# GpSimd makes no low parts at the end; accumulations in four banks, gates in pairs of heads, merge and output projection in quarters

### What does this kernel compute?

```python
def hybrid_layer(xn, ...):
    proj = jnp.einsum('bsd,dc->bsc', xn, w_in)
    q_n, kv_n, g_n, z_n, qkv_d, z_d, mg = jnp.split(proj, offs, axis=-1)
    ...
    o_nsa = o_nsa.reshape(B, S, NSA_WIDTH) * jax.nn.silu(z_n)      # gate, 8 heads of 64
    ...
    o_dil = o_dil.reshape(B, S, DIL_WIDTH) * jax.nn.silu(z_d)
    mg = jax.nn.sigmoid(mg.reshape(B, S, 2, D_MODEL))
    merged = (mg[:, :, 0] * jnp.einsum('bsc,cd->bsd', o_nsa, w_br_nsa)
              + mg[:, :, 1] * jnp.einsum('bsc,cd->bsd', o_dil, w_br_dil))
    return jnp.einsum('bsd,de->bse', merged, w_out)

h = h + hybrid_layer(rmsnorm(h, norm_g), ...)
return rmsnorm(h, final_g)
```

### Which lines change?

GpSimd's five low parts go to VectorE, in the order of the chunks. Once the last scores are read, their two PSUM banks take accumulations too. The silu gate is transposed earlier, copied to SBUF by ScalarE, and applied to two pairs of heads at a time, so that the first half of a branch projection waits for two pairs alone. The branch outputs are gated, added and transposed in quarters of 256 columns, each quarter in a PSUM bank of its own, and the output projection goes in four parts per half. The square-root table load has a place of its own (`TB`), and `ORDER` is rearranged from item 17 on.

```diff
 S16 Wh PV15 Wh Z1:0 Wl Wh Wl X16 Z1:1 N16 Wl E
-S17 T16 K2.0:0 L16 E X17 K2.0:1 O15 Wh N17 ZT0 PV16 G0
+S17 T16 K2.0:0 L16 E X17 K2.0:1 O15 Wh N17 ZT0 PV16 G0 ZT1 G1
 S18 E T17 K2.1:0 X18 K2.1:1 L17 Wh Wl N18 Wl Wh Wl
 S19 PV17 E X19 T18 V1.0:0 V1.0:1 N19 L18 E Wh Wl Wh Wl Wh Wl
-S20 T19 PV18 MG1:0 V1.1:0 MG1:1 Wh X20 V1.1:1 N20 L19 E Wh E
-S21 O17 X21 T20 V1.2:0 V1.2:1 Wl N21 PV19 K3.0:0 E K3.0:1 O19 L20 K3.1:0 E K3.1:1 Wl V1.3:0 Wh Wl E V1.3:1 E
-S22 Wh Wh T21 PV20 BRnsa.0:0 Wl X22 BRnsa.0:1 L21 Wh N22 PV21 E Wl O21
-S23 Wh Wh T22 MG2:0 Wl X23 Wl MG3:0 Wh N23 L22 Wl Wh PV22 Wl Wh T23 MG2:1 Wl Wh Wh PV23 E L23 Wl Wh MG3:1 Wl O23 Wh Wl
-    ZT1 Wh BRnsa.1:0 E G1 BRnsa.1:1 Wl BRdil.0:0 Wh E BRdil.0:1 BRdil.1:0 E Wh Wh BRdil.1:1 Wl MT0 E Wh Wh ME0 MT1 Wl
-    WO.0:0 Wl ME1 Wh Wh Wh Wl WO.1:0 Wh Wl Wl WO.0:1 WO.1:1 E E
+S20 T19 PV18 MG1:0 V1.1:0 MG1:1 Wh X20 V1.1:1 N20 L19 E Wh Wl E PV19 O17 T20 V1.2:0 Wl K3.0:0
+S21 O19 X21 E L20 E V1.2:1 K3.0:1 N21 G2 K3.1:0 E Wh K3.1:1 V1.3:0 Wl E V1.3:1 Wh Wh
+S22 T21 PV20 Wl X22 Wh BRnsa.0:0 L21 N22 Wl BRnsa.0:1 E PV21 O21 T22 Wh Wh X23 Wl
+S23 Wl MG3:0 Wh MG2:0 N23 Wh Wh L22 PV22 T23 Wl MG2:1 Wh MG3:1 Wh Wh Wl E Wl Wh Wl E PV23 L23 Wl BRdil.1:0 Wl BRdil.0:0 Wl O23
+    Wl Wh G3 BRnsa.1:0 BRdil.0:1 Wh BRdil.1:1 TB Wl Wl Wh E MT0 Wl Wh BRnsa.1:1 Wh E MT1 ME0 WO.0:0 Wl WO.1:0 Wl E MT2 MT3 ME1
+    Wh Wl Wl ME2 Wh Wh Wl WO.1:1 WO.0:1 ME3 WO.0:2 Wh WO.0:3 WO.1:2 Wl WO.1:3 Wh Wl E E
...
 STEPS = [(UNIT_NAMES[word[:-2]], int(word[-1])) for word in WORDS if ":" in word]
-UNITS = [u for u, part in STEPS if part == 1]
+
+
+def parts_in(u):
+
+    return 4 if u[0] == "WO" else 2
+
+
+UNITS = [u for u, part in STEPS if part == parts_in(u) - 1]
 UNIT = {u: j for j, u in enumerate(UNITS)}
 
 
+NBANK = 4
+
+
 def make_banks():
 
-    bank, ordinal, free, count = {}, {}, [0, 1], [0, 0]
-    for u, part in STEPS:
+    bank, ordinal, free, count = {}, {}, [0, 1], [0] * NBANK
+    for word in WORDS:
+        if word == f"S{NITEM - 1}":
+            free += [2, 3]
+        if ":" not in word:
+            continue
+        u, part = UNIT_NAMES[word[:-2]], int(word[-1])
         if part == 0:
             bank[u] = free.pop(0)
             count[bank[u]] += 1
             ordinal[u] = count[bank[u]]
-        else:
+        if part == parts_in(u) - 1:
             free.append(bank[u])
     return bank, ordinal
...
-    n = NCHUNK[u[0]]
-    qs = range(part * n // 2, (part + 1) * n // 2) if u[0] in OWN_CHUNKS else range(n)
+    n, parts = NCHUNK[u[0]], parts_in(u)
+    qs = range(part * n // parts, (part + 1) * n // parts) if u[0] in OWN_CHUNKS else range(n)
     return [(chunk_key(u), q) for q in qs]
...
-POOL_CUTS = [i for i, c in enumerate(CHUNKS) if c in ((("BR", 0, 1), 1), (("BR", 1, 0), 1), (("BR", 1, 1), 1), (("WO", 1), 1), (("WO", 1), 3))]
-VECTOR_CUTS = [i for i in range(len(CHUNKS)) if i not in POOL_CUTS]
...
+TURNS = [step for step in SCHEDULE if step[0] in ("QT", "T", "ZT")]
...
+        def turned_free(step):
+
+            k = TURNS.index(step) if step in TURNS else len(TURNS)
+            kind, n = TURNS[k - 1]
+            return {"QT": (s_ql, 2 * (n + 1)), "T": (s_tl, n + 1), "ZT": (s_zts, n + 1)}[kind]
...
-                for c in POOL_CUTS:
-                    pool.wait_ge(s_wh, c + 1)
-                    given, high, low = cut_operands(c)
-                    nc.gpsimd.tensor_tensor(low, given, high.bitcast(f32), ALU.subtract).then_inc(s_wl_pool, 1)
...
+                    elif BANK[u] >= 2:
+                        pe.wait_ge(s_max, STAT0[NITEM])
...
-                        if kind == "BR" and part == 0:
-                            pe.wait_ge(s_ogl, u[1] + 1)
+                        if kind == "BR":
+                            pe.wait_ge(s_ogl, 2 * u[1] + part + 1)
                         if kind == "WO":
                             pe.wait_ge(s_ml, part + 1)
-                        n = NCHUNK[kind] // 2
+                        n = NCHUNK[kind] // parts_in(u)
...
-                    if i == 0 or i == FIRST_DIL:
-                        pe.wait_ge(s_ql, 2 * (i // FIRST_DIL + 1))
-                    else:
-                        pe.wait_ge(s_tl, i)
-                    if i == FIRST_DIL + 1:
-                        pe.wait_ge(s_og, 1)
+                    pe.wait_ge(*turned_free(("T", i)))
...
-                        pe.wait_ge(s_tl, FIRST_DIL + 1 if w == 0 else NITEM)
+                        pe.wait_ge(*turned_free(step))
                         for p in range(NPAIR):
                             last = nc.tensor.transpose(turned[:, p * P:(p + 1) * P], silu[:, w, p * P:(p + 1) * P], ident[:, :])
                         last.then_inc(s_zt, 1)
                     elif step[0] == "MT":
-                        h = step[1]
-                        pe.wait_ge(s_merged, h + 1)
-                        if h == 0:
-                            pe.wait_ge(s_og, 2)
-                        for k in range(KT // 2):
-                            c = h * HALF + k * P
-                            last = nc.tensor.transpose(turned[:, c:c + P], merged[:, h, k * P:(k + 1) * P], ident[:, :])
+                        m = step[1]
+                        pe.wait_ge(s_merged, m + 1)
+
+                        if m == 0:
+                            pe.wait_ge(*turned_free(step))
+                            pe.wait_ge(s_o, o_done(NITEM - 1))
+                        for k in (2 * m, 2 * m + 1):
+                            last = nc.tensor.transpose(ps[:, 4 + m, k % 2 * P:(k % 2 + 1) * P], merged_row[:, k * P:(k + 1) * P], ident[:, :])
                         last.then_inc(s_mt, 1)
...
+                    elif step[0] == "ZT":
+                        w = step[1]
+                        act.wait_ge(s_zt, w + 1)
+                        nc.scalar.activation(silu[:, w, :], turned[:, 0:HALF], ACT.Copy).then_inc(s_zts, 1)
                     elif step[0] == "G":
-                        w = step[1]
-                        act.wait_ge(s_og, w + 1)
-                        nc.scalar.activation(og[w][0][:, :, :], o_t[w][:, :, :], ACT.Copy, scale=0.5).then_inc(s_ogh, 1)
-                        if w:
-
-                            nc.scalar.activation(fstat[:, 5:6], eps[:, :], ACT.Sqrt).then_inc(s_warm, 1)
+                        n = step[1]
+                        w, pairs = n // 2, slice(n % 2 * 2, n % 2 * 2 + 2)
+                        act.wait_ge(s_og, n + 1)
+                        nc.scalar.activation(og[w][0][:, pairs, :], o_t[w][:, pairs, :], ACT.Copy, scale=0.5).then_inc(s_ogh, 1)
+                    elif step[0] == "TB":
+
+                        nc.scalar.activation(fstat[:, 5:6], eps[:, :], ACT.Sqrt).then_inc(s_warm, 1)
                     elif step[0] == "ME":
-                        h = step[1]
-                        act.wait_ge(s_mt, h + 1)
-                        nc.scalar.activation(merged_h[:, 4 * h:4 * h + 4, :], turned[:, h * HALF:(h + 1) * HALF].rearrange("p (k q) -> p k q", q=P),
+                        m = step[1]
+                        act.wait_ge(s_mt, m + 1)
+                        nc.scalar.activation(merged_h[:, 2 * m:2 * m + 2, :], ps[:, 4 + m, 0:QUARTER].rearrange("p (k q) -> p k q", q=P),
                                              ACT.Copy, scale=0.5).then_inc(s_mh, 1)
...
-                        nc.vector.scalar_tensor_tensor(mix, mix, 1.0, ps[:, b, :], ALU.add, ALU.mult).then_inc(s_free[b], 1)
-                        if branch:
-                            dve.wait_ge(*evicted(u))
-                            dve.wait_ge(*evicted(("BR", 0, h)))
-                            nc.vector.tensor_tensor(merged[:, h, :], merged[:, h, :], mix, ALU.add).then_inc(s_merged, 1)
+
+                        second = UNIT[u] > UNIT[("BR", 1 - branch, h)]
+                        if second:
+                            dve.wait_ge(*evicted(("BR", 1 - branch, h)))
+                        for j in range(2):
+                            cols = slice(j * QUARTER, (j + 1) * QUARTER)
+                            gated = nc.vector.scalar_tensor_tensor(mix[:, cols], mix[:, cols], 1.0, ps[:, b, cols], ALU.add, ALU.mult)
+                            if j:
+                                gated.then_inc(s_free[b], 1)
+                                waited = evicted(u)
+                            else:
+                                gated.then_inc(s_mix, 1)
+                                waited = s_mix, [v for v in UNITS if v[0] == "BR"].index(u) + 1
+                            if second:
+                                dve.wait_ge(*waited)
+                                nc.vector.tensor_tensor(merged[:, h, cols], merged[:, h, cols], mix_dil[:, h, cols], ALU.add).then_inc(s_merged, 1)
...
                     elif step[0] == "G":
-                        w = step[1]
-                        dve.wait_ge(s_zt, w + 1)
-                        dve.wait_ge(s_o, o_done(FIRST_DIL - 1 if w == 0 else NITEM - 1))
```

(54 more changed lines are left out.)

### Where does the old version spend its time?

The page is one execution under the profiler, slowest core; times in us unless marked ns, Lnnn a source line. Parts: engine busy times, 40 slices in busy tenths (PEclk is TensorE's granted clock), DMA queues, the critical chain, the costliest instruction groups (busy, mean ns, idle before and its releaser), DMA issues.

```text
span 330.6 us, 4802 instructions; the slowest of 8 cores (326.2 to 330.6 us)
## 1 busy us (share of the span) xinstructions
PE 304.6 (92%) x1809; PEld 267.5 (81%) x1809; DVE 232.9 (70%) x420; ACT 205.5 (62%) x345; POOL 24.0 (7%) x29
## 2 busy tenths in 40 slices
PE   0498999999999999999999999999999999996792
PEld 0398988889988888888998998889999898785581
DVE  0597952758888867989767776777545548995973
ACT  1778665734554576776745476788564558969322
POOL 1060000000000010000000100000000000036230
PEclk9999999999999999999999999999999999997898
DMA  6798661121120510315221542306235048888401
GB/s 159 282 273 270 191 214 43 63 65 63 58 70 0 179 47 15 127 64 189 66 65 63 164 154 67 128 0 193 63 127 192 0 129 241 269 255 281 163 0 63
DMA packets 16406, 41.83 MB, mean 127 GB/s; under 512 B 1632, under 2 KB 7808, under 8 KB 16256
## 3 DMA queue, kind: packets, MB, share of 16 engines
q1 hardware_dynamic: 14976, 37.23, 34.8%
q0 software_dynamic: 1264, 3.78, 3.7%
q10 hardware_dynamic: 144, 0.52, 0.7%
HBM read 41.00 MB, written 0.52 MB: 126 GB/s over the span
## 4 chain that ended last, share of the span: by engine, by line
PE 80%; DVE 10%; DMA 5%; ACT 3%; issue 2%; SPq 0%; ACTq 0%; DVEq 0%
PE ps L518 20%; PE ps L519 19%; PE ps L520 19%; PE ps L719 6%; PE ps L690 5%; DMA xt<-in_x 5%; PE ps L673 3%; PE ps L672 3%; DVE wl L938 3%; DVE xl L938 1%; PE ps L629 1%; DVE pt L1118 1%; PE ps L530 1%; DVE xn L1047 1%; DVE prob L1093 1%
## 5 line engine op out<-in xcount | busy, mean ns | idle before, releaser
L518 PE MATMUL ps<-wh,xh 128*128 128x256 f32 (+1 forms) x224 | 71.8, 321 | 1.4 <-issue 0.7
L519 PE MATMUL ps<-wl,xh 128*128 128x256 f32 (+1 forms) x224 | 69.6, 311 | 0.0
L520 PE MATMUL ps<-wh,xl 128*128 128x256 f32 (+1 forms) x224 | 69.6, 311 | 0.0
L938 DVE TENSOR_TENSOR wl<-raw,wh 128x1024 fp32r<-128x1024 f32 x47 | 58.9, 1266 | 6.2 <-ACT wh L773 5.9
L773 ACT ACTIVATE wh<-raw 128x1024 fp32r<-128x1024 f32 x48 | 49.6, 1054 | 19.1 <-PE ps L520 17.9
L518 PE MATMUL ps<-xh,wh 128*128 128x512 f32 (+2 forms) x136 | 52.2, 384 | 0.0
L520 PE MATMUL ps<-xh,wl 128*128 128x512 f32 (+2 forms) x136 | 51.4, 378 | 0.0
L519 PE MATMUL ps<-xl,wh 128*128 128x512 f32 (+2 forms) x136 | 51.3, 377 | 0.0
L518 PEld LDWEIGHTS ps<-wh,xh 128*128 128x128 f32 x224 | 43.0, 192 | 4.6 <-issue 0.9
L520 PEld LDWEIGHTS ps<-wh,xl 128*128 128x128 f32 x224 | 42.9, 192 | 2.3
L519 PEld LDWEIGHTS ps<-wl,xh 128*128 128x128 f32 x224 | 43.0, 192 | 1.8
(11 more groups left out here) (192 smaller groups left out, 481.1 us busy)
## 6 DMA issues: line engine op xcount, KB each, us to landing
raw<-in_w_chunks SPq DMA_DIRECT2D x50, 512.0 KB, 3.9
xt<-in_x SPq DMA_DIRECT2D x8, 512.0 KB, 7.8
over_h<-in_w_chunks SPq DMA_DIRECT2D x6, 512.0 KB, 6.1
over_l<-in_w_chunks SPq DMA_DIRECT2D x6, 512.0 KB, 6.8
w<-in_w POOLq DMA_DIRECT2D x1, 1024.0 KB, 6.6
norm_gb<-in_norm_g ACTq DMA_DIRECT2D x1, 512.0 KB, 8.3
table<-in_tab_slc POOLq DMA_DIRECT2D x1, 512.0 KB, 8.6
table<-in_tab_dil POOLq DMA_DIRECT2D x1, 512.0 KB, 5.2
```

The source lines that it names most:

```text
L518: nc.tensor.matmul(dst, lh, rh, start=first, stop=False, skip_group_check=True)
L519: nc.tensor.matmul(dst, lh, rl, start=False, stop=False, skip_group_check=True)
L520: return nc.tensor.matmul(dst, ll, rh, start=False, stop=last, skip_group_check=True)
L938: nc.vector.tensor_tensor(low, given, high.bitcast(f32), ALU.subtract).then_inc(s_wl, 1)
```

### How long did it take before?

| what | value |
|---|---|
| median of 3 runs | 332.88 us |
| span of the profiled execution, slowest core | 330.6 us (cores 326.2 to 330.6) |
| PE busy | 304.6 us (92%) |
| VectorE busy | 232.9 us (70%) |
| ScalarE busy | 205.5 us (62%) |
| GpSimd busy | 24.0 us (7%) |
| PE share of the chain that ended last | 80% |
| PE busy, 300 to 310 us | 8.03 us |
| PE busy, 310 to 320 us | 8.95 us |

### What was predicted before the run?

TensorE was taken as the bound, nearly always busy up to about 285 us. Pauses and slow clock of 8.3 us, less 3.3 us kept, gave a 5.0 us gain: 332.9 - 5.0 = 327.9 us, between 325.3 and 331.6.

### Did it help?

Faster: a run takes 1.2% less time than it did.

The changed kernel takes 328.34 us (median of 4 runs, 327.97 to 328.91), against 332.81 us (331.99 to 333.41) for the kernel before in the same rounds: a ratio of 0.9876, 95% interval 0.9855 to 0.9896, or 4.5 us less.

What follows compares the result with a forecast made beforehand.

Steps and rivals of the forecast that it cites:

- an edit that the working had priced at 1.6 us alone: End of GpSimd's subtractions: the merge addition would take 0.69 us and not 2.32, 1.6 us on the path.
- Two pauses of TensorE: Near the kernel's end, PE waits 2.7 us for the dilated gate's low part and 2.2 us for the merged rows.
- the low clock around them: Mean granted clock of 0.83 in ten microseconds around each pause: 1.7 us lost in each, about 3.4 us.
- the half gates, the banks and the quarters: PE has branch matmuls during the last gate, and first output matmuls wait for 256 merged columns, not 512; no separate size.
- one stretched addition, that of the merge: Merge addition beside a GpSimd subtraction: 2.32 us against 0.69 without, 1.6 us on the path.
- 6.1 us of low parts: Five low parts of 1.22 us added to VectorE, busy 6.96 and 9.97 us in the two ten-microsecond stretches.
- the way to the slower side: VectorE bounds the last 40 us, holds weights back and makes new PE pauses: 335 us; chance of slower 0.09.
- what GpSimd stretched: VectorE time lengthened by GpSimd's work, said to come back to VectorE; no total given.
- 2 us of waits and 1.3 us of slow clock: What PE keeps, with VectorE late for the last gate and some low parts: 3.3 us of the 8.3.

### Why was the prediction right in its number and wrong in its cause?

The prediction said 327.9 us (325.3 to 331.6), faster with a chance of 0.86. Measured were 328.34 us. That the number is so near is in part luck: it came by an edit that the working had priced at 1.6 us alone.

**The main cause is that GpSimd's five subtractions (low parts of weights) ended, not the finer pieces.** They had made VectorE's operations longer on the way to TensorE's two last pauses, and the low clock came with those pauses. The kernel before, with only these low parts moved to VectorE, took 327.96 us, a ratio of 0.9872; the whole change gives 0.9876. The changed kernel with the five low parts back on GpSimd took 333.17 us, slower than before by a ratio of 1.0023. The finer gates, the merge in quarters, the four banks and the new order together gave nothing that these runs can tell, with GpSimd's subtractions or without them.

- *Right: what could be gained.* Two pauses of TensorE (PE in the profile), one for the gate's low part and one for the merged rows, 4.9 us together, and the low clock around them, 3.4 us, were taken as the most that the change could remove. On core 2, the first branch matmul to the last output matmul takes 50.1 us before and 45.1 us with the low parts moved alone: 5.0 us, made up of 1.7 us of waits (from 5.6 to 3.9 us; both have 0.7 us of a third wait, for a low part of the weights) and 3.4 us of clock, to rounding. So on this core the larger part of the gain is clock.
- *Wrong: what takes the pauses away.* The prediction gave this mostly to the half gates, the banks and the quarters, and counted for GpSimd only the 1.6 us of one stretched addition, that of the merge. It missed that the subtraction ahead of the last heads' sum (4.57 us for two in place of 2.35) and the gate's low part (1.46 in place of 0.69) lie on the same path to the gate pause, 3.0 us more. With the low parts moved alone, the gate's low part was done at 298.91 in place of 300.75 us, 1.8 us earlier, since one of the moved low parts (1.1 us) now lies ahead of it, and the pause went from 2.7 to 1.2 us. The long operations were in the timeline before.
- *Wrong: what VectorE has to bear.* 6.1 us of low parts were counted as an addition to an engine with little room, and were the ground for the way to the slower side; that VectorE gets back what GpSimd stretched was said, but given no size. In fact GpSimd had cost VectorE 6.8 us in stretched operations to take 6.1 us off it. VectorE's busy time went from 232.9 to 233.0 us. Where five subtractions that nobody reads ran on GpSimd beside VectorE's own low parts, VectorE was busy 241.2 in place of 231.9 us with as many instructions, and the kernel took 336.05 us: it is the holding up that costs, not late results.
- *Near: what stays.* Forecast were 2 us of waits and 1.3 us of slow clock. Core 2 has 1.9 us in its three waits at the gate and the merge, 0.5 us in a new one, for the silu gate's rows that ScalarE copies, and no slow clock; cores 6 and 7 lose 2.9 us to a clock of 0.81. That the clock can fall after a pause without any GpSimd work shows in the old form with the low parts moved and two more subtractions on VectorE ahead of the last gate: PE paused 3.0 us there, and the clock fell on all eight cores, for 330.31 us.
- *Why the pieces don't pay.* From the first silu transposes to the last output matmul core 2 takes 104.4 us in the changed kernel and 104.3 us in the old form with the low parts moved. The listed waits are 1.1 us shorter in the changed one (2.8 against 3.9 us), but there are more of them (six against four). The rest comes back between matmuls, in gaps too short for the list: the profile counts 101.8 us of PE busy in that stretch against 100.7, for as many matmul records (593). I have not traced it further. Core 2 had a clock of 1.00 throughout in both, so the 0.81 of cores 6 and 7 does not hide a gain there. Under the new order, a branch projection that waits for the whole gate cost 5.9 us (334.22 us), and an output projection that waits for merged halves 6.9 us (335.21 us), so the order relies on the pieces. The four banks were not tried alone.

### What carries over to other kernels?

Before an engine is given work to relieve another, look at the other's operations that run at the same time: if they are longer than their twins elsewhere (3.4 us against 1.22, 2.3 against 0.69), the help may cost more than it takes over. When a change bundles several edits, price the plainest one alone first; here the move of five subtractions gave all of it. A pause of TensorE costs more than its length when the clock falls behind it: 1.7 or 3.4 us on a core here, behind pauses of 2.6 us and more, and nothing in the two forms whose longest pauses were 0.9 and 1.3 us. So a pause that has such a fall behind it is the one to shorten first.

### What did the runs show of the hardware that was not expected?

- A VectorE operation with two SBUF inputs that begins while GpSimd subtracts out of SBUF ends after GpSimd does (3.39 to 3.43 us in place of 1.22, 1.72 in place of 0.69, 2.14 in place of 0.42), and one with an input in PSUM is not held (0.67 us). One that began 0.49 us ahead of GpSimd's kept its 1.23 us, and GpSimd's took 2.94 us in place of 2.40.
- The clock did not fall after every long pause: in the changed kernel with GpSimd's low parts back, cores 5 and 6 had waits of 2.6 and 2.7 us and stayed at 1.00, and core 2 stayed at 1.00 after 3.1 us and fell after a second wait of 2.9 us.
- Cores 6 and 7 of the changed kernel ran at a granted clock of 0.81 from about 295 to 310 us with no pause of 0.9 us or more from 290 us on; a matmul of 512 columns started every 0.26 us in place of 0.23.
